# Down biases of the first expert item in four groups of 32 rows, and weight units split in two halves

### What does this kernel compute?

```python
def expert_block(args):
    xb, e = args
    gu = xb @ w_gate_up[e] + b_gate_up[e]
    gate = jnp.minimum(gu[:, :D_EXPERT], SWIGLU_LIMIT)
    up = jnp.clip(gu[:, D_EXPERT:], -SWIGLU_LIMIT, SWIGLU_LIMIT)
    glu = gate * jax.nn.sigmoid(SWIGLU_ALPHA * gate)
    return ((up + 1.0) * glu) @ w_down[e] + b_down[e]

y = y.at[row_tok].add(out * row_w[:, None])
```

### What was edited?

Three things are done. The bias products of the first item run on four groups of 32 rows: the gates are turned as four copies (`gate_l`, with a copy of them in every 32 columns), the bias matrix is laid out as 128 rows by 256 columns, and the eight products stand together, ahead of the wait for the result. `gate_l` is written earlier on VectorE. Each weight unit is rounded and subtracted in two halves of its columns, and TensorE waits for the first half before a unit's first product and for the second half in the middle of its first pass over k. The last unit of each feed-forward waits for both.

```diff
-            act.activation(w_hi[:, u % SR, 0:w], ring[:, u % R, 0:w], ACT.Copy).then_inc(ph.hi, 1)
+            for p in range(2):
+                cs = slice(p * (w // 2), (p + 1) * (w // 2))
+                act.activation(w_hi[:, u % SR, cs], ring[:, u % R, cs], ACT.Copy).then_inc(ph.hi, 1)
...
-            dve.wait_ge(ph.hi, u + 1 + i * per)
-            dve.tensor_tensor(w_lo[:, u % SR, 0:w], ring[:, u % R, 0:w], f32(w_hi[:, u % SR, 0:w]), ALU.subtract).then_inc(ph.lo, 1)
+            for p in range(2):
+                cs = slice(p * (w // 2), (p + 1) * (w // 2))
+                dve.wait_ge(ph.hi, 2 * u + p + 1 + 2 * i * per)
+                dve.tensor_tensor(w_lo[:, u % SR, cs], ring[:, u % R, cs], f32(w_hi[:, u % SR, cs]), ALU.subtract).then_inc(ph.lo, 1)
...
-        def products(pe, out, w, x, k0, k1, start, stop, **kw):
+        def wait_unit(pe, ph, u, i=0, per=0, part=1):
+            pe.wait_ge(ph.lo, 2 * u + part + 1 + 2 * i * per)
+
+        def products(pe, out, w, x, k0, k1, start, stop, rest=None, **kw):
             for k in range(k0, k1):
+                if rest is not None and k == (k0 + k1) // 2:
+                    wait_unit(pe, *rest)
...
         def project_first(pe, ph, u, t, kind, src, hand):
-            wait_unit(pe, ph, u)
+            wait_unit(pe, ph, u, part=0)
...
             for k in range(KB):
                 xh, xl = src[k]
+                if k == KB // 2:
+                    wait_unit(pe, ph, u)
...
-        bdn_s = area(56, 4)[0:E, :]
+        bdn_s = area(56, 1)
...
             def turn_gates(pe):
-                pe.wait_ge(s_gt, 2)
+                pe.wait_ge(s_gt, 3)
                 for t_ in range(NT):
-                    mm = pe.transpose(bank[0][0:E, t_ * P:(t_ + 1) * P], gates[:, t_, :], ident)
+                    mm = pe.transpose(bank[0][:, t_ * P:(t_ + 1) * P], big[:, GATE + t_ * P:GATE + (t_ + 1) * P], ident)
...
+                def sums(q_, half):
+                    return bank[(0, 1, 4, 5)[2 * (q_ // 2) + half]][:, (q_ % 2) * S:(q_ % 2 + 1) * S]
+                if first:
+                    for a in range(2):
+                        for r in range(4):
+                            rs = slice(E * r, E * r + E)
+                            pe.matmul(sums(2 * (r // 2) + a, r % 2), bdn_s[rs, a * P:(a + 1) * P], gt[rs, :], start=(a == 0), stop=False, skip_group_check=True)
                 pe.wait_ge(m_ys, i + 2)
                 for q_ in range(4):
                     for half in range(2):
-                        d = 4 * half + q_
-                        o = bank[(0, 1, 4, 5)[2 * (q_ // 2) + half]][:, (q_ % 2) * S:(q_ % 2 + 1) * S]
-                        if first:
-                            pe.matmul(o, bdn_s[:, d * P:(d + 1) * P], gt[0:E, :], start=True, stop=False)
-                        mm = pe.matmul(o, ys[CAP * half:CAP * half + CAP, q_ * P:(q_ + 1) * P], selt[CAP * half:CAP * half + CAP, :], start=not first, stop=True)
+                        mm = pe.matmul(sums(q_, half), ys[CAP * half:CAP * half + CAP, q_ * P:(q_ + 1) * P], selt[CAP * half:CAP * half + CAP, :], start=not first, stop=True, skip_group_check=first)
...
-            act.activation(gt[0:E, :], bank[0][0:E, 0:S], ACT.Copy).then_inc(s_gtc, 1)
+            act.activation(gt, bank[0][:, 0:S], ACT.Copy).then_inc(s_gtc, 1)
...
-        "bdown": a["b_down"][0],
+        "bdown": a["b_down"][0].reshape(E, 2, 2, 2, P).transpose(2, 1, 0, 3, 4).reshape(P, 2 * P),
```

More of the change, by code:

```diff
@@ L260, in split_dve @@
             w = ph.cols(u)
-            dve.wait_ge(ph.hi, u + 1 + i * per)
-            dve.tensor_tensor(w_lo[:, u % SR, 0:w], ring[:, u % R, 0:w], f32(w_hi[:, u % SR, 0:w]), ALU.subtract).then_inc(ph.lo, 1)
-        def wait_unit(pe, ph, u, i=0, per=0):
-            pe.wait_ge(ph.lo, u + 1 + i * per)
-        def products(pe, out, w, x, k0, k1, start, stop, **kw):
+            for p in range(2):
[5 more added lines that the diff above has]
+        def products(pe, out, w, x, k0, k1, start, stop, rest=None, **kw):
             for k in range(k0, k1):
+                if rest is not None and k == (k0 + k1) // 2:
+                    wait_unit(pe, *rest)
                 (wh, wl), (xh, xl) = w(k), x(k)
@@ L428, in project @@
         def project(pe, ph, u, t, kind, src, kc=KB, i=0, per=0, tper=None, between=None):
-            wait_unit(pe, ph, u, i, per)
+            wait_unit(pe, ph, u, i, per, part=0)
             tile_free(pe, t, i, per if tper is None else tper)
@@ L436, in project @@
                     between(pe)
+                rest = None if h else (ph, u, i, per)
                 if kind == "T":
-                    mm = products(pe, o[:, h * S:(h + 1) * S], lambda k: (wh[:, k, h * P:(h + 1) * P], wl[:, k, h * P:(h + 1) * P]), lambda k: src[k], 0, kc, True, True)
+                    mm = products(pe, o[:, h * S:(h + 1) * S], lambda k: (wh[:, k, h * P:(h + 1) * P], wl[:, k, h * P:(h + 1) * P]), lambda k: src[k], 0, kc, True, True, rest)
                 else:
-                    mm = products(pe, o[:, h * S:(h + 1) * S], lambda k: (src[k][0][:, h * P:(h + 1) * P], src[k][1][:, h * P:(h + 1) * P]), lambda k: (wh[:, k, :], wl[:, k, :]), 0, kc, True, True)
+                    mm = products(pe, o[:, h * S:(h + 1) * S], lambda k: (src[k][0][:, h * P:(h + 1) * P], src[k][1][:, h * P:(h + 1) * P]), lambda k: (wh[:, k, :], wl[:, k, :]), 0, kc, True, True, rest)
             mm.then_inc(ph.done, 1)
@@ L580, in run @@
                     if u >= R:
-                        sp.wait_ge(ph.lo, u - R + 1)
+                        sp.wait_ge(ph.lo, 2 * (u - R + 1))
                     sp.dma_start(ring[:, u % R, 0:width], dram[u, :, 0:width]).then_inc(ph.arrived[u % R], 16)
@@ L708, in half @@
                 if h == 0:
-                    wait_unit(pe, POST_PH, u)
+                    wait_unit(pe, POST_PH, u, part=0)
                     if n >= 3:
@@ L715, in half @@
                 o = ubank(n)[:, h * S:(h + 1) * S]
+                rest = None if h else (POST_PH, u)
                 if n in V_UNIT:
-                    mm = products(pe, o, lambda k: (hts[k][0][:, h * P:(h + 1) * P], hts[k][1][:, h * P:(h + 1) * P]), lambda k: (wh[:, k, :], wl[:, k, :]), 0, KB, True, True)
+                    mm = products(pe, o, lambda k: (hts[k][0][:, h * P:(h + 1) * P], hts[k][1][:, h * P:(h + 1) * P]), lambda k: (wh[:, k, :], wl[:, k, :]), 0, KB, True, True, rest)
                 else:
-                    mm = products(pe, o, lambda k: (wh[:, k, h * P:(h + 1) * P], wl[:, k, h * P:(h + 1) * P]), lambda k: hts[k], 0, KB, True, True)
+                    mm = products(pe, o, lambda k: (wh[:, k, h * P:(h + 1) * P], wl[:, k, h * P:(h + 1) * P]), lambda k: hts[k], 0, KB, True, True, rest)
                 if h:
@@ L1919, in out_unit @@
                 last = j == FB // 2 - 1
-                wait_unit(pe, POST_PH, u, i, UP)
+                wait_unit(pe, POST_PH, u, i, UP, part=1 if last else 0)
                 if j == 0:
@@ L1926, in out_unit @@
                 for k, d in order:
+                    if not last and k == 1 and d == 0:
+                        wait_unit(pe, POST_PH, u, i, UP)
                     hb = (2 * j + k) % 4
@@ L2068, in sp_ @@
                         u = u0 + 5 + n_
-                        sp.wait_ge(post_lo, u - R + 1 + i * UP)
+                        sp.wait_ge(post_lo, 2 * (u - R + 1) + 2 * i * UP)
                         sp.dma_start(ring[:, u % R, :], post[bass.ds(i * UP + u, 1), :, :].rearrange("a p n -> (a p) n")).then_inc(post_in[u % R], 16)
@@ L2572, in free_at_start @@
             if l < 2:
-                sp.wait_ge(pre_lo, N_PRE - 2 * (1 - l))
+                sp.wait_ge(pre_lo, 2 * (N_PRE - 2 * (1 - l)))
             elif l < 4:
@@ L2866, in moe_dve @@
             ins.then_inc(s_sw0, 1)
+            dve.tensor_copy(gate_l, gates.unsqueeze(2).to_broadcast([P, NT, LEVELS, E])).then_inc(s_gt, 1)
             dve.wait_ge(s_ps, 2)
@@ L2873, in moe_dve @@
             dve.tensor_tensor(pos_l, posp.unsqueeze(2).to_broadcast([P, NT, LEVELS, E]), c("level").unsqueeze(1).unsqueeze(3).to_broadcast([P, NT, LEVELS, E]), ALU.add)
-            dve.tensor_copy(gate_l, gates.unsqueeze(2).to_broadcast([P, NT, LEVELS, E]))
             dve.wait_ge(s_ps, 3)
```

### What does the profiler show before the change?

One profiled execution on the slowest core, in us unless ns is written; L12 is line 12 of the kernel. 1 busy time (PEld: TensorE's weight loads), 2 busy tenths in 40 slices (PEclk: granted clock), 3 DMA queues, 4 the chain that ended last, 5 costly groups with the idle time before them and its releaser, 6 DMA issues.

```text
span 2738.9 us, 50257 instructions
## 1 busy us (share of the span) xinstructions
PE 2640.5 (96%) x20220; PEld 2166.7 (79%) x20220; DVE 1429.8 (52%) x2681; ACT 998.4 (36%) x1563; POOL 0.2 (0%) x4
## 2 busy tenths in 40 slices
PE   7999999999999999988899999999999999998998
PEld 7986555555555655667899979998889899987998
DVE  5752233233323333367566757666565566665665
ACT  5442122221211221235444565443444444454443
POOL 0000000000000000000000000000000000000000
PEclk9998899999999999999999999999999999999999
DMA  6456799999999999953355424554333255532552
GB/s 252 156 189 260 328 429 429 429 428 429 428 428 428 429 429 428 429 209 107 117 185 184 158 93 155 183 184 152 111 124 124 93 183 181 181 117 93 183 180 98
DMA packets 64248, 665.62 MB, mean 243 GB/s; under 512 B 7136, under 2 KB 7264, under 8 KB 8320
## 3 DMA queue, kind: packets, MB, share of 16 engines
q1 hardware_dynamic: 64128, 663.90, 62.4%
HBM read 662.82 MB, written 1.05 MB: 242 GB/s over the span
## 4 chain that ended last, share of the span: by engine, by line
PE 90%; DVE 6%; ACT 3%; issue 1%; DMA 0%; DVEq 0%; ACTq 0%; SPq 0%
PE bank L2710 17%; PE bank L272 16%; PE bank L273 15%; PE bank L274 15%; PE bank L2728 8%; PE bank L2700 5%; PE bank L2767 2%; DVE w_lo L262 2%; PE bank L2717 2%; ACT w_hi L254 2%; PE bank L1152 1%; PE bank L737 1%; PE bank L757 1%; PE bank L1160 1%; PE bank L1189 1%
## 5 line engine op out<-in xcount | busy, mean ns | idle before, releaser
L262 DVE TENSOR_TENSOR w_lo<-ring,w_hi 128x2048 fp32r<-128x2048 f32 (+1 forms) x244 | 557.4, 2284 | 306.5 <-ACT w_hi L254 306.3
L272 PE MATMUL bank<-ht_hi,w_hi 128*128 128x256 f32 x2112 | 611.2, 289 | 3.5 <-DVE w_lo L262 3.1
L273 PE MATMUL bank<-ht_lo,w_hi 128*128 128x256 f32 x2112 | 598.0, 283 | 0.0
L274 PE MATMUL bank<-ht_hi,w_lo 128*128 128x256 f32 x2112 | 597.9, 283 | 0.0
L254 ACT ACTIVATE w_hi<-ring 128x2048 fp32r<-128x2048 f32 (+1 forms) x244 | 464.2, 1902 | 306.4 <-PE bank L274 289.9
L272 PEld LDWEIGHTS bank<-ht_hi,w_hi 128*128 128x128 f32 x2112 | 405.7, 192 | 15.3 <-issue 8.6
L273 PEld LDWEIGHTS bank<-ht_lo,w_hi 128*128 128x128 f32 x2112 | 405.9, 192 | 3.5 <-issue 3.4
L274 PEld LDWEIGHTS bank<-ht_hi,w_lo 128*128 128x128 f32 x2112 | 405.4, 192 | 0.0
L2710 PE MATMUL bank<-ring,big 128*64 128x256 f32 x2048 | 239.5, 387 | 0.0
L2710 PE MATMUL bank<-moe_w,big 128*64 128x256 f32 x2048 | 235.2, 382 | 0.0
L2899 DVE TENSOR_SCALAR big<-bank,big 128x64 f32<-128x64 f32 x256 | 60.8, 279 | 333.1 <-PE bank L2717 333.1
(11 more groups left out here) (394 smaller groups left out, 4143.4 us busy)
## 6 DMA issues: line engine op xcount, KB each, us to landing
ring<-post SPq DMA_DIRECT2D x213, 1024.0 KB, 4.8
ring<-wgu SPq DMA_DIRECT2D x64, 2048.0 KB, 13.6
moe_w<-wgu SPq DMA_DIRECT2D x64, 2048.0 KB, 15.3
big<-wdn SPq DMA_DIRECT2D x32, 2048.0 KB, 17.5
moe_w<-wdn SPq DMA_DIRECT2D x32, 2048.0 KB, 16.2
ring<-pre SPq DMA_DIRECT2D x28, 1024.0 KB, 4.8
ring<-post SPq DMA_DIRECT2D x3, 768.0 KB, 4.2
con<-consts SPq DMA_DIRECT2D x1, 1427.5 KB, 13.4
```

The costliest lines, as they stand in the source:

```text
L262: dve.tensor_tensor(w_lo[:, u % SR, 0:w], ring[:, u % R, 0:w], f32(w_hi[:, u % SR, 0:w]), ALU.subtract).then_inc(ph.lo, 1)
L272: pe.matmul(out, wh, xh, start=start and k == k0, stop=False, **kw)
L273: pe.matmul(out, wh, xl, start=False, stop=False, **kw)
L274: mm = pe.matmul(out, wl, xh, start=False, stop=stop and k == k1 - 1, **kw)
```

### How fast was the old version?

| what | value |
| --- | --- |
| time, median of 3 runs (lowest to highest) | 2742.55 us (2739.4 to 2744.25) |
| the profiled execution: time, span of its trace | 2740.68 us, 2738.9 us |
| TensorE products busy (PE) | 2640.5 us, 96% of the span |
| VectorE busy (DVE) | 1429.8 us, 52% |
| ScalarE busy (ACT) | 998.4 us, 36% |
| w_hi rounding, L254, ACT, mean of 244 | 1902 ns |
| w_lo subtraction, L262, DVE, mean of 244 | 2284 ns |
| the same at its shortest (128x1536) and median (128x2048) | 1750 ns, 2293 ns |
| share of the chain that ended last: PE, DVE, ACT | 90%, 6%, 3% |

### Did it help?

The kernel now needs 1.4% less time.

| what | before | after |
| --- | --- | --- |
| time, median | 2742.73 us | 2702.63 us |
| lowest to highest | 2739.4 to 2744.25 us | 2702.0 to 2702.92 us |
| the profiled execution: time, span | 2740.68 us, 2738.9 us | 2702.42 us, 2700.2 us |
| waits of TensorE for w_lo, summed | 36.2 us | 19.9 us |
| w_hi rounding, mean of one, and count | 1902 ns, 244 | 1046 ns, 488 |

The ratio is 0.9858, with a 95% interval of 0.9846 to 0.9871: 40.1 us faster.

The account below looks back on a forecast made before the run. TensorE was taken as the bound where the change acts, busy 2640.5 of 2738.9 us. 2742.55 - 12.5 (bias products) - 10 (weight units) + 2 (added DVE instructions) = 2722 us, range 2714 to 2732.

Parts of the forecast that it names:

- The bias stretch: First expert item: eight bias and eight result products take 3.5 us in place of 16.06, so 12.5 us go.
- carried-on clock: Second expert item's gate and up products: a low clock carrying on there gives back about 2 us, a smaller miss.
- The gain stays through the weight transfers: Expert stage: transfer share 0.20 in 275:285, queue empty, so later weights only start sooner and the 12.5 us stay gone.
- The weight units: TensorE's waits for w_lo at eleven places: splitting units in halves saves 10 us.
- 1.9 at the start: TensorE's w_lo wait at the kernel's start: 1.9 us saved.
- 1 at the entry of the second model: TensorE's w_lo wait at the second model's entry: 1 us saved.
- the nine waits inside the projections: TensorE's nine w_lo waits of L272: 7 us saved over all nine.
- up to 2.1 us: Weight units: TensorE may begin after the first half of rounding and of subtraction, up to 2.1 us sooner.
- The charge for more instructions: Attention stretches where TensorE waits for DVE: two instructions for one cost about 0.12 us a unit; 2 us charged.

### Why the kernel became faster by twice what was predicted

The change made the kernel 40.1 us faster (2742.73 to 2702.63 us, ratio 0.9858 with a 95% interval of 0.9846 to 0.9871). Two causes add up. With the new bias products alone the kernel was 16.3 us faster: 16 small products that alternated between 32 and 64 rows for 16.06 us now stand in two groups and take 3.00 us. With the units in halves alone it was 25.7 us faster: TensorE's waits for w_lo, the subtracted rest of each weight unit, fell from 36.2 to 19.9 us. The prediction gave the two parts 12.5 and 8 us, 20.5 in all.

**The bias stretch: right, and well sized.** The prediction took 3.5 us for the eight bias and eight result products of the first item in place of 16.06; they took 3.00. The reason that it gave was row groups that run side by side. The runs show that these work only because the bias products also stand together. With four row groups but the old alternating order the kernel gained nothing (ratio 1.000, each product still 0.62 us at the full clock and 1.15 us at the lower one). With the products together but all on the same 32 rows it gained 11.7 us, and the stretch took 8.26 us. So the larger part of the cost in the kernel before was the change between products of 32 and of 64 rows at every instruction: mending the order alone takes away 7.8 of the 13.06 us. The Trainium skill, page "TensorEngine Tiling (Array Packing)", section "Key Properties", says that a change of tiling mode, not merely of tile, drains TensorE, while different tiles can work in parallel. The traces agree: eight result products among themselves take 1.93 us, 0.24 us each, and 0.62 us each when they alternate with the bias products. That the drain is what fills the 0.62 us no run shows directly.

**The low clock: part of the stretch, and about 3 us left out of the sum.** In the kernel before the granted clock fell in the middle of the alternating products, to 0.50 (1.2 GHz), with TensorE busy throughout. At 0.62 us each the sixteen products would have taken about 10 us, so some 6 of the 16.06 us were the low clock (an estimate from the two product times). It also carried on into the second item's first gate and up product, which took 5.44 us. The prediction named such a carried-on clock as a possible miss of the changed kernel; but there the clock stays at 1.00 (2.4 GHz) and the product takes 3.6 us, so it was a gain of 1.8 us. Another 1.3 us came in the first item's first gate and up product, ahead of the stretch: it lay partly on the lower clock and took 6.15 us, and now takes 4.87. That comes with the halves and not with the bias products: with the halves alone it took 4.86 us, with the bias products alone 6.08.

**The gain stays through the weight transfers: right.** The prediction had the transfers idle during the slow products, so that faster ones lose nothing. DMA share was 0.20 in the last ten microseconds of them, and the items behind run at the same pace after the change: the distance between the two traces stays at 24.3 us from 300 to 1186 us, with the transfers at about 425 GB/s in both.

**The weight units: the mechanism right, the size wrong; this step failed.** The prediction counted 10 us from shorter waits for w_lo: 1.9 at the start, 1 at the entry of the second model and 7 over the nine waits inside the projections. The traces show 2.9, 1.0 and 12.4 us, together 16.3 (waits of 36.2 us before and 19.9 after). It had the latency nearly right, "up to 2.1 us": a late unit's first product stood 4.30 us behind the start of its rounding, and now 2.37 us, 1.9 us less. The term for the nine waits was too small, as it was not added up wait by wait. Four of them, of 3.7, 3.0, 3.0 and 3.0 us, each lost 1.9 us, and the other five, of 1.65, 1.48 and three times 0.53 us, vanished whole: 7.7 + 4.7 = 12.4 us. At the start up to 1 us is scatter: the same wait was 13.9 to 14.9 us in the four kernels with whole units. With the halves kept but TensorE waiting for a whole unit the w_lo waits were 28.5 us, so overlap between rounding and subtraction takes away 7.7 of the 16.3 us and the early start 8.6; what the early start is worth in time, 3.5 us between the profiled executions or 10.6 between medians of runs that scatter by 12, stays open.

**The charge for more instructions: it didn't come.** The prediction took off 2 us for 0.12 us more of VectorE work per unit. The two halves together take 2.36 us in the timeline where the whole unit took 2.29, so 0.07 us more, and VectorE's busy time grew from 1429.8 to 1440.6 us. The waits of TensorE for anything other than w_lo summed to 51.5 us before and 51.1 after: a little lost at some places (0.9 us for a sum of squares, 0.8 us for the first split of the activations), as much won at others.

**The miss, added up.** Between the two profiled spans the gain is 38.7 us, 18.2 more than predicted. The w_lo waits are 6.3 us of that, the clock around the stretch 3.1, the charge that didn't come 2.4, the bias stretch 0.6, and 5.8 us stand in no term of the prediction.

**What stays open.** Of those 5.8 us about 3 are clock once more. Behind the expert stage TensorE worked 49.8 us at the clock of 0.50 before the change and 43.7 after; if half of such time is lost, as the product times of 0.62 and 1.15 us suggest, that is 3 us. Whether the halves bring this or it is scatter the runs don't separate: with the bias products alone or merely reordered, kernels whose code there is that of the kernel before, the same figure was 44.0 and 53.4 us. About 1 us more is w_lo again: where a wait of 0.53 us vanished, the products behind came forward by 0.69 us, so the sums of waits fall a little short. The rest isn't traced.

### What carries over to other kernels?

Keep small products of one row height (the rows of the array that they use) together. Where products of 32 and 64 rows alternate, look at the time of one product against its time among its own kind; more row groups gain nothing before the order is mended. Where TensorE waits behind two engines in series, halve the unit and let it start on the first half, and size the gain wait by wait: the smaller of the wait and the latency saved, since short waits go whole.

### What did the runs show of the hardware?

TensorE's granted clock fell from 1.00 to 0.50 while the profile shows it busy without a gap: in the kernel before at about 271.6 us, 2.7 us after the alternating 32-row and 64-row products began, and so again with four row groups and the same order. With the bias products together on one group of 32 rows it fell too. With four groups together, 3.00 us long, it stayed at 1.00. Busy time alone therefore didn't keep the clock up in these runs.

At the full clock a small float32 product of 256 columns took 0.62 us where 32-row and 64-row products alternated, on one row group or on four; among their own kind eight 64-row products on two row groups took 0.24 us each and eight 32-row products on four row groups 0.13 us each (1.07 us in all).
